# The end of the MLP: gate multiplied into the last product's weight sums, and two quadrants' gate and residual moved to GpSimd and ScalarE

### What is the reference?

```python
def layer_norm(x, g, b):
    xf = x.astype(jnp.float32)
    mu = xf.mean(-1, keepdims=True)
    var = jnp.square(xf - mu).mean(-1, keepdims=True)
    return ((xf - mu) * lax.rsqrt(var + EPS)).astype(x.dtype) * g + b

def sq_relu_mlp(u, w1, w2):
    return jnp.square(jax.nn.relu(u @ w1)) @ w2

        y_x = sq_relu_mlp(x * (1.0 + mx[:, 4]) + mx[:, 3], w_mlp1[l], w_mlp2[l])
        x = layer_norm(ALPHA * x + mx[:, 5] * y_x, ln2_g[l], ln2_b[l])
```

### What was edited?

GpSimd multiplies the gate's first 512 columns into each of the eight right operands of the last product (`gated`), so that this product arrives in PSUM with the gate in it, and `last` adds it straight from PSUM. Gate and residual of quadrants "12" and "11" of the second half leave VectorE: ScalarE multiplies the residual tiles by ALPHA, GpSimd multiplies the quadrant's tile by the gate and adds the scaled residual, tile by tile ("12" and then "11" of each tt). VectorE waits for GpSimd's tile before its statistics. The two residual buffers are loaded in that new order.

```diff
+        gated = [cc for cc in range(NCH) if kept(cc) and PRODS[cc // CH][0]]
...
-        pre_index = lambda hf, key, tt: 16 * hf + 4 * PRE_ORDER.index(key) + tt
+        by_pool = lambda hf, key: hf == 1 and key[0] == "1"
+
+        def pre_index(hf, key, tt):
+            if by_pool(hf, key):
+                return 24 + 2 * tt + ("12", "11").index(key)
+            return 16 * hf + 4 * PRE_ORDER.index(key) + tt
-        PREFETCH = [(hf, key, tt) for hf in range(2) for key in PRE_ORDER for tt in range(4) if not in_rows(hf, key, tt)]
+        PREFETCH = sorted(((hf, key, tt) for hf in range(2) for key in PRE_ORDER for tt in range(4) if not in_rows(hf, key, tt)),
+                          key=lambda one: pre_index(*one))
+
+        def residual_tile(key, tt):
+            if in_rows(1, key, tt):
+                half = int(key[1]) - 1
+                return flat(y2[tt])[:, half * 512:(half + 1) * 512]
+            return x1[PREFETCH.index((1, key, tt)) % X1N]
...
+                elif cc in gated:
+                    act.wait_ge(y_sum, len(chunk_sums) + gated.index(cc) + 1)
...
+            def scale_residual(tt):
+                for key in ("12", "11"):
+                    if in_rows(1, key, tt):
+                        act.wait_ge(y2_in[tt], rows_at(tt))
+                    else:
+                        n = PREFETCH.index((1, key, tt))
+                        act.wait_ge(x1_in[n % X1N], 16 * (n // X1N + 1))
+                    nc.scalar.activation(residual_tile(key, tt), residual_tile(key, tt), ACT.Copy, scale=ALPHA).then_inc(x_scaled, 1)
+            steps(chunk_high, first, before_ln, lambda *_: None, last, scale_residual)
...
                 y = quad(key, tt)
-                dve.wait_ge(add_set, adds_before(pr) + len(DVE_ADDS[PRODS[pr][1]]) * (tt + 1))
-                residual(hf, key, tt)
+                if by_pool(hf, key):
+                    dve.wait_ge(pre_set, k + 1)
+                else:
+                    dve.wait_ge(add_set, adds_before(pr) + len(DVE_ADDS[PRODS[pr][1]]) * (tt + 1))
+                    residual(hf, key, tt)
                 nc.vector.bn_stats(stats[:, t, half, :], y).then_inc(stat_set, 1)
                 if key in ("22", "11") and tt == 3 and pr < LAST:
-                    norms(hf, FINISH[PRODS[pr][1]][0], 4, k)
+                    norms(hf, FINISH[PRODS[pr][1]][0], 4, 16 * hf + 4 * PRE_ORDER.index(key) + tt)
...
-            def before_last(tt):
-                dve.wait_ge(add_set, adds_before(LAST))
-                residual(1, "11", tt)
-
             def last():
                 for tt in range(4):
-                    k, part = pre_index(1, "11", tt), y1[tt % YN][:, 0, :]
                     y = quad("11", tt)
+                    dve.wait_ge(pre_set, pre_index(1, "11", tt) + 1)
                     dve.wait_ge(tt_done, 4 * LAST + tt + 1)
-                    nc.vector.tensor_tensor(part, bank[:, 4 * (LAST % 2) + tt, :], gate[:, 0:512], ALU.mult).then_inc(last_mid, 1)
-                    dve.wait_ge(last_mid, tt + 1)
-                    nc.vector.tensor_tensor(y, y, part, ALU.add).then_inc(add_set, 1)
+                    nc.vector.tensor_tensor(y, y, bank[:, 4 * (LAST % 2) + tt, :], ALU.add).then_inc(add_set, 1)
                     dve.wait_ge(add_set, adds_before(LAST) + tt + 1)
                     nc.vector.bn_stats(stats[:, tt, 0, :], y).then_inc(stat_set, 1)
-                    norms(1, tt, 1, k)
+                    norms(1, tt, 1, 28 + tt)
                     scale(1, tt)
-            steps(chunk_low, evacuate, before_ln, finish, last, before_last)
...
+                if cc in gated:
+                    pool.wait_ge(gate_step, 2)
+                    pool.wait_ge(y1_in[cc % YN], 16 * (cc // YN + 1))
+                    nc.gpsimd.tensor_tensor(y1[cc % YN], y1[cc % YN], gate[:, None, 0:512].to_broadcast([P, 2, 512]), ALU.mult).then_inc(y_sum, 1)
...
-            steps(chunk_sum, lambda *_: None, lambda *_: None, lambda *_: None, lambda: None)
+            def residual(tt):
+                dve_adds = adds_before(LAST - 1) + len(DVE_ADDS[PRODS[LAST - 1][1]]) * (tt + 1)
+                for key in ("12", "11"):
+                    k, half, y = pre_index(1, key, tt), int(key[1]) - 1, quad(key, tt)
+                    pool.wait_ge(add_set, dve_adds)
+                    nc.gpsimd.tensor_tensor(y, y, gate[:, half * 512:(half + 1) * 512], ALU.mult).then_inc(mid, 1)
+                    pool.wait_ge(mid, k + 1)
+                    pool.wait_ge(x_scaled, k - 24 + 1)
+                    nc.gpsimd.tensor_tensor(y, y, residual_tile(key, tt), ALU.add).then_inc(pre_set, 1)
+
+            steps(chunk_sum, lambda *_: None, lambda *_: None, lambda *_: None, lambda: None, residual)
```

More of the change, by code:

```diff
@@ L1898, in stage_mlp @@
         rows_at = lambda e: 16 * (1 + sum(1 for k in range(len(chunk_sums)) if k % Y2N == e))
-        mid, pre_set, stat_set, step, var_set, std_set, last_mid, centred, scaled, last_stored = (sem(n) for n in (
-            "mid", "pre_set", "stat_set", "step", "var_set", "std_set", "last_mid", "centred", "scaled", "last_stored"))
+        mid, pre_set, stat_set, step, var_set, std_set, x_scaled, centred, scaled, last_stored = (sem(n) for n in (
+            "mid", "pre_set", "stat_set", "step", "var_set", "std_set", "x_scaled", "centred", "scaled", "last_stored"))
         out_stored = [sem(f"out_stored{half}") for half in (1, 2)]
@@ L2030, in chunk @@
                     sp.wait_ge(m_done, NP * (PAIRS - 1) + 2 * cc + 2)
-                if kept(cc) and hf:
+                if cc in gated:
                     for e in range(YN):
@@ L2250, in last @@
                     root(1, t, 1)
-            steps(chunk_high, first, before_ln, lambda *_: None, last)
+            def scale_residual(tt):
[7 more added lines that the diff above has]
+            steps(chunk_high, first, before_ln, lambda *_: None, last, scale_residual)
         @block.vector
@@ L2401, in residual @@
                 dve.wait_ge(mid, k + 1)
[L2402 to L2408, removed]
+                n = PREFETCH.index((hf, key, tt))
+                dve.wait_ge(x1_in[n % X1N], 16 * (n // X1N + 1))
+                x_tile = x1[n % X1N]
                 nc.vector.scalar_tensor_tensor(out=y, in0=x_tile, scalar=ALPHA, in1=y, op0=ALU.mult, op1=ALU.add).then_inc(pre_set, 1)
                 dve.wait_ge(pre_set, k + 1)
-            def before_last(tt):
-                dve.wait_ge(add_set, adds_before(LAST))
-                residual(1, "11", tt)
             def last():
                 for tt in range(4):
-                    k, part = pre_index(1, "11", tt), y1[tt % YN][:, 0, :]
                     y = quad("11", tt)
+                    dve.wait_ge(pre_set, pre_index(1, "11", tt) + 1)
                     dve.wait_ge(tt_done, 4 * LAST + tt + 1)
-                    nc.vector.tensor_tensor(part, bank[:, 4 * (LAST % 2) + tt, :], gate[:, 0:512], ALU.mult).then_inc(last_mid, 1)
-                    dve.wait_ge(last_mid, tt + 1)
-                    nc.vector.tensor_tensor(y, y, part, ALU.add).then_inc(add_set, 1)
+                    nc.vector.tensor_tensor(y, y, bank[:, 4 * (LAST % 2) + tt, :], ALU.add).then_inc(add_set, 1)
                     dve.wait_ge(add_set, adds_before(LAST) + tt + 1)
                     nc.vector.bn_stats(stats[:, tt, 0, :], y).then_inc(stat_set, 1)
-                    norms(1, tt, 1, k)
+                    norms(1, tt, 1, 28 + tt)
                     scale(1, tt)
-            steps(chunk_low, evacuate, before_ln, finish, last, before_last)
+            steps(chunk_low, evacuate, before_ln, finish, last)
         @block.gpsimd
```

### Where does the old version spend its time?

The page is one execution under the profiler, slowest core; times in us unless marked ns, Lnnn a source line. Parts: engine busy times, 40 slices in busy tenths (PEclk is TensorE's granted clock), DMA queues, the critical chain, the costliest instruction groups (busy, mean ns, idle before and its releaser), DMA issues. The chain is left out here.

```text
span 3059.0 us, 43133 instructions
## 1 busy us (share of the span) xinstructions
PE 2935.8 (96%) x15760; PEld 2204.8 (72%) x15760; DVE 2279.2 (75%) x3178; ACT 1318.7 (43%) x1891; POOL 1392.7 (46%) x837
## 2 busy tenths in 40 slices
PE   5999978999999999999989979999999999999997
PEld 3889865566666566665658858887888888888786
DVE  4445456788888888788767788777777668887778
ACT  3222233444444444444433455555555544433442
POOL 1233324676867767686742243333333144314420
PEclk7999989999999999999999989999999999999999
DMA  6132379524353432433137875447444487887883
GB/s 261 60 87 78 101 233 325 121 72 86 93 119 95 85 80 63 93 66 84 47 121 254 291 287 195 152 153 310 155 152 152 179 326 289 301 317 285 290 293 136
DMA packets 252012, 526.64 MB, mean 172 GB/s; under 512 B 35568, under 2 KB 110832, under 8 KB 240624
## 3 DMA queue, kind: packets, MB, share of 16 engines
q1 hardware_dynamic: 245296, 498.33, 50.4%
q10 hardware_dynamic: 6528, 25.82, 2.1%
HBM read 363.19 MB, written 160.76 MB: 171 GB/s over the span
## 5 line engine op out<-in xcount | busy, mean ns | idle before, releaser
L1332 DVE TENSOR_REDUCE h_mpart<-a_mx 128x1 f32<-128x512 f32 x920 | 537.7, 632 | 153.1 <-PE a_mx L1430 140.3
L1264 POOL TENSOR_TENSOR a_acc_p<-a_acc_p,a_pf 128x1024 f32<-128x1024 f32 x240 | 579.8, 2416 | 158.0 <-ACT a_pf L1313 127.4
L1313 ACT ACTIVATE a_pf<-o_y 128x1024 f32<-128x1024 f32 x432 | 441.6, 1026 | 386.8 <-PE o_y L1477 379.8
L2492 PE MATMUL f_bank<-slots,f_wx 128*128 128x512 f32 x2304 | 535.5, 393 | 13.4 <-DMA slots<-s_uc 7.9
L2500 PE MATMUL f_bank<-slots 128*128 128x512 f32 x2352 | 537.4, 389 | 1.0 <-DVE slots L2271 1.0
L2492 PEld LDWEIGHTS f_bank<-slots,f_wx 128*128 128x128 f32 x2304 | 436.7, 190 | 107.2 <-DMA slots<-s_uc 9.9
L2500 PEld LDWEIGHTS f_bank<-slots 128*128 128x128 f32 x2352 | 441.0, 188 | 94.3 <-DVE slots L2271 2.8
L2438 POOL TENSOR_TENSOR f_work<-raw_rows 128x512 f32<-128x512 f32 x160 | 220.6, 1380 | 381.3 <-DVE f_wx L2264 369.5
L2447 POOL TENSOR_TENSOR f_y<-f_y,raw_rows 128x1024 f32<-128x1024 f32 x72 | 198.9, 2763 | 338.9 <-DMA raw_rows<-in_w 338.9
L2285 DVE TENSOR_TENSOR f_work<-f_work,f_bank 128x512 f32<-128x512 f32 x256 | 174.4, 681 | 135.2 <-ACT f_work L2163 124.4
L553 PE MATMUL p_main<-win_hi,u_hi 128*128 128x512 f32 (+2 forms) x528 | 197.3, 374 | 15.1 <-PEq L75 14.4
(11 more groups left out here) (279 smaller groups left out, 5080.0 us busy)
## 6 DMA issues: line engine op xcount, KB each, us to landing
raw_rows<-s_hx SPq DMA_DIRECT2D x112, 512.0 KB, 4.3
f_y<-in_w SPq DMA_DIRECT2D x104, 512.0 KB, 5.6
raw_rows<-in_w SPq DMA_DIRECT2D x72, 512.0 KB, 5.9
raw_rows<-in_w SPq DMA_DIRECT2D x32, 1024.0 KB, 4.8
s_hx<-stream SPq DMA_DIRECT2D x128, 256.0 KB, 2.7
s_hx<-f_work SPq DMA_DIRECT2D x96, 256.0 KB, 2.0
raw_rows<-in_w_ada SPq DMA_DIRECT2D x8, 2048.0 KB, 8.5
low<-s_mix SPq DMA_DIRECT2D x32, 512.0 KB, 5.5
```

The lines of the kernel that those rows point to most:

```text
L1264: nc.gpsimd.tensor_tensor(acc[:, :], left[:, :], pf[(b * KT + kt) % NPF][:, :], ALU.add).then_inc(added_p, 1)
L1313: nc.scalar.activation(pf[n % NPF][:, :], sc[n % 2][:, :], ACT.Exp, scale=SCALES[0 if is_mla(b) else 1]).then_inc(exped, 1)
L1332: nc.vector.reduce_max(mpart[b % 2][:, s + 4 * half, k:k + 1], bank(("pair", c), half)[:, 0:CHUNKS[k][1]], AX.X).then_inc(mx_read, 1)
L2492: mm = nc.tensor.matmul(by_pair(bank[:, m % 8, :]), w[:, k], x[s][:, :, k * P:(k + 1) * P], start=(k == 0 and j == 0), stop=(k == 3 and j ...
```

### How long did it take before?

| | us |
|---|---|
| median of 3 runs | 3060.04 |
| lowest and highest | 3057.68 and 3062.76 |
| span of the profiled execution | 3059.0 |
| TensorE busy in the span | 2935.8 (96%) |
| VectorE busy | 2279.2 (75%) |
| ScalarE busy | 1318.7 (43%) |
| GpSimd busy | 1392.7 (46%) |
| VectorE busy in 3020 to 3030 us | 9.63 of 10 |
| GpSimd busy in 2960 to 3059 us | 0.00 |

### What was predicted before the run?

VectorE was taken to set the end: GpSimd from 3015.3, 14 x 1.38 us and 0.7 for statistics start the final tiles at 3035.3; plus 21.2 gives 3056.5 against 3055.88. Predicted 3060.5 us, range 3056.0 to 3065.5.

### Faster or slower?

Change in run time: +0.35%.

The changed kernel took 3074.58 us (median of 5 runs, 3072.69 to 3077.96) beside 3060.04 us for the kernel before on the same chip (5 runs, 3057.68 to 3064.20): a ratio of 1.0035, 95% interval 1.0019 to 1.0051. The two medians by themselves lie 14.5 us apart, a ratio of 1.0048, which the interval holds too. So the change is slower by 0.2 to 0.5%.

What follows compares the result with a forecast made beforehand.

Steps and rivals of the forecast that it cites:

- VectorE's four final tiles set the end, and TensorE has time to spare: Last 50 us: VectorE sets the end; TensorE waits some 2 to 3 us for the last chunk, ending before its tile is wanted.
- A final tile takes 5.30 us instead of 6.03: Four final tiles on VectorE: without the multiply from PSUM (0.73 us), each takes 5.30 us, four 21.2.
- VectorE waits for the fourth tile of quadrant 12 on GpSimd before its final tiles: VectorE's queue before the final tiles: quadrant 12's statistics need GpSimd's fourteenth operation, so it waits until 3034.6, plus 0.7 for statistics.
- The weight multiplies hide behind data loaded ahead, and GpSimd starts the residuals at 3015.3: Late chunks: most 2.76 us multiplies are hidden; last weight lands by 3012.51, its product ends near 3015.3, then residual operations start.
- Fourteen GpSimd operations at 1.38 us, 19.3 us: GpSimd's residual work before the final tiles: 14 x 1.38 us from 3015.3, ending at 3034.6.
- The sum: VectorE's end: final tiles start at 3035.3, plus 21.2 gives 3056.5, against 3055.88 before; about +0.6 us, no change.
- The strongest way to a slower end: GpSimd's operations take 1.73 us, its start slips to 3018, final tiles begin near 3043; time 3068 us.
- What VectorE gives up is thus spent waiting for GpSimd: Kernel's tail: work removed from VectorE is offset by its wait for GpSimd, about +0.6 us, no change.

### Why was the prediction wrong?

The change made the kernel slower (3074.58 us against 3060.04; ratio 1.0035, interval 0.19% to 0.51% slower), where no change was forecast (3060.5 us, range 3056.0 to 3065.5). The main cause is that GpSimd's eight multiplies of weight sums blocked VectorE, which had little time to spare (in the kernel before it was busy for 47 of the 50 us from 2980 to 3030): six of the eight each stretched a VectorE instruction with its operands in SBUF, five of them by 1.5 to 2.2 us, 10.1 together, and one by 1.1; at the other two VectorE was waiting or adding from PSUM. VectorE's delay put off the load of the last weight, and so GpSimd's residual work, for which VectorE waits before its final tiles. With eight such multiplies whose result nobody reads, added alone to the kernel before, the time was 3074.91 us (ratio 1.0043), seven VectorE instructions were stretched by 14.4 us together, and the final tiles began 14.2 us later. The Trainium skill states the rule in "SBUF — State Buffer", section "Who interferes with whom": "A DVE instruction with two SBUF inputs contends with a GpSimd instruction that reads SBUF" (DVE is VectorE). The trace agrees: 3.42 us against 1.21 for two inputs in SBUF, and no stretch (2.47 us for four) for additions with one input in PSUM.

Point by point:

- *VectorE's four final tiles set the end, and TensorE has time to spare.* Right. TensorE's last matmul ended at 3060.63, and its tile was wanted at 3064.32. But its waits for the last three chunks came to 11.8 us, where 2 to 3 us were forecast for the last one (2.86 measured).
- *A final tile takes 5.30 us instead of 6.03.* Right: 5.28.
- *VectorE waits for the fourth tile of quadrant 12 on GpSimd before its final tiles.* Right: that tile ended at 3047.85, its statistics started at 3047.88, and the final tiles at 3048.49.
- *The weight multiplies hide behind data loaded ahead, and GpSimd starts the residuals at 3015.3.* This step failed. GpSimd started at 3025.93, 10.6 us later. I priced the multiplies as a station of the chunk's chain, and asked only whether their result came in time; that they would hold up VectorE had no term in the sum. Up to 3012.1, five of VectorE's instructions were stretched by 10.1 us together (2.08, 2.03, 1.54, 2.24 and 2.20). VectorE's own subtractions release the next loads (one ended at 3018.11, and SyncE issued them from 3018.14 on), so the load of the last weight was issued at 3018.62 instead of 3007.81, and the residuals started later by about as much. More came behind it: at the third-last chunk VectorE waited another 3.33 us for the rounding behind the multiply, and from there four more instructions were stretched by 4.2 us, three of them by the residual operations. Together these 17.6 us are what the last chunk's low part was late by, counted from the same earlier instruction. That low part did not set the end: VectorE still waited 4.50 and then 4.54 us for GpSimd before its last two statistics of quadrant 12.
- *Fourteen GpSimd operations at 1.38 us, 19.3 us.* Mis-sized: 21.9 us (3025.93 to 3047.85). The first six took 1.91 us each, with a wait of 0.51 for ScalarE among them, as VectorE was still at the chunks and each engine blocked the other; the last eight took 1.31 each.
- *The sum.* The forecast of 3056.5 for VectorE's end, plus 10.6 for the late start and 2.6 for the slower operations, is 3069.7; measured 3069.69.
- *The strongest way to a slower end* named 3068 us, with GpSimd's operations at 1.73 us and its start at 3018, because each chunk's weight passes one engine more. The direction came, the mechanism only in small part, so that it lay nearer to 3074.58 than the forecast is luck: the operations took 1.57 us, the start was 3025.93, and two extra copies on ScalarE in the same place of the chain, 2.1 us a chunk, brought the final tiles 3.9 us later and the time to 3065.13 (ratio 1.0011, interval 0.9997 to 1.0026).
- *What VectorE gives up is thus spent waiting for GpSimd.* True of the residuals: with only gate and residual of the two quadrants on GpSimd and ScalarE the kernel took 3068.16 us (ratio 1.0020), its final tiles starting 2.5 us later than before, though VectorE had sixteen instructions less. There GpSimd waited 3.78 us for the scaled residuals, which stood behind the last chunk in ScalarE's queue; I had left that wait out.

The trace of before held the sign. In its timeline, start and length first, a weight sum on GpSimd and a subtraction on VectorE:

```profile
2937.15 2.87 POOL L2447 TENSOR_TENSOR f_y<-f_y,raw_rows 128x1024 f32<-128x1024 f32 x1 [3.99 <-DMA raw_rows<-in_w]
2937.70 3.41 DVE L2271 TENSOR_TENSOR slots<-f_y,slots 128x1024 fp32r<-128x1024 f32 x1
```

The same subtraction takes 1.22 us in the stretch after 2940, where GpSimd is idle. And in the page's groups its mean over the kernel is 1445 ns. I took the lengths of the quiet stretch for VectorE, and put GpSimd's work into that very stretch.

### What carries over to other kernels?

Before work goes from VectorE to GpSimd, look at what VectorE does at that moment: where it runs instructions with two operands in SBUF back to back, a GpSimd operation can cost it most of that operation's own length (about 2.1 of 2.4 us here), even if nobody waits for the result. Compare the length of one VectorE line in stretches with and without GpSimd; the difference is the price, and it doesn't show as idle time. And an engine that takes over work must also be asked when its inputs come, by the order in its own and its suppliers' queues.

### What was not expected of the hardware?

A VectorE instruction on 4 values a partition was held up like the long ones: the scalar operation that adds epsilon to the variances takes 0.17 us in the kernel before and took 1.71 in the changed one, from 2988.81 to 2990.52, while a GpSimd multiply ran from 2988.10 to 2990.50. It has one input. The Trainium skill says in "SBUF — State Buffer", section "Who interferes with whom", that `tensor_scalar` can enter a mode that takes the shared pair of ports. The row is in keeping with that; no run here tried what that mode needs.

When the last chunks came late, TensorE waited 5.10, 3.85 and 2.86 us for them, 11.8 in all, and its granted clock fell, by stretches of 10 us (busy time of PE, PEld, DVE, ACT and POOL, then PEclk, DMA share, GB/s):

```profile
3020.00:3030.00 10.00, 2.92 (x6) 1.82 (x6) 8.55 (x7) 8.00 (x11) 8.78 (x6) 0.53 0.24 93
3030.00:3040.00 10.00, 6.58 (x15) 4.70 (x16) 7.59 (x9) 0.18 (x1) 9.77 (x7) 0.50 0.00 0
3040.00:3050.00 10.00, 10.00 (x43) 8.22 (x42) 2.73 (x6) 1.27 (x2) 9.69 (x9) 0.94 0.47 166
```

At 0.50, that is 1.2 GHz, six matmuls took 2.93 us (from 3030.56), against 1.52 at full clock (2.4 GHz). In the kernel before the clock stayed at 1.00 until 3040. Here it cost nothing at the end, since TensorE's last matmul still ended 3.7 us before the final tile that needed it (3060.63 and 3064.32). Had GpSimd's chain alone ended more than 3.7 us earlier, TensorE would by these rows have set the end; that is an estimate, and no run shows it.
